# Attention scores from rounded and residual parts of the turned queries and keys

## The diff under test

The scores use fp32r operands. After the turning, ScalarE copies `qT` and `kT` into rounded parts `qT_hi` and `kT_hi` (one instruction of 128x1024 each, behind slices 20 and 28), and VectorE subtracts to get `qT_lo` and `kT_lo` (the same size, behind the same slices). For each head TensorE takes three products for the lower 128 query rows with all 256 keys, and three for the upper 128 rows with the first 128 keys. The scores stand after slice 27 instead of 26.

```diff
--- before.py
+++ after.py
@@ -81,7 +81,8 @@
 OUT0_LAST = (19, 21, 23, 31)
 OUT0_EVICT = (23, 25, 27)
 TURN_Q, TURN_K = 15, 24
-SCORES_AT = 26
+SCORES_AT = 27
+SPLIT_Q, SPLIT_K = 20, 28
 TURN_P, VALUES_AT, GATE_ROWS_AT, TURN_U, SPLIT_U = 2, 4, 7, 8, 13
 DW_ROWS = TAPS * KT // 4
 
@@ -134,6 +135,10 @@
         rope_t = at("rope_t", Dr + 8 * KB, [P, MT, NCOL])
         qT = at("qT", Dr + 12 * KB, [P, G, SEQ])
         kT = at("kT", Dr + 16 * KB, [P, G, SEQ])
+        qT_hi = at("qT_hi", Dr + 26 * KB, [P, G, SEQ], f32r)
+        qT_lo = at("qT_lo", Dr + 12 * KB, [P, G, SEQ], f32r)
+        kT_hi = at("kT_hi", Dr + 8 * KB, [P, G, SEQ], f32r)
+        kT_lo = at("kT_lo", Dr + 16 * KB, [P, G, SEQ], f32r)
         probs = at("probs", Dr + 20 * KB, [P, G, 3 * P])
         junk0 = at("junk0", Dr + 12 * KB, [P, NCOL])
         y0 = at("y0", Dr, [P, MT, D])
@@ -217,6 +222,8 @@
         rms_ready = sem("rms_ready")
         rope_step = sem("rope_step")
         qT_ready, kT_ready = sem("qT_ready"), sem("kT_ready")
+        qhi_ready, khi_ready = sem("qhi_ready"), sem("khi_ready")
+        qlo_ready, klo_ready = sem("qlo_ready"), sem("klo_ready")
         s_done = sem("s_done")
         max_ready = sem("max_ready")
         negmax_ready = sem("negmax_ready")
@@ -581,11 +588,12 @@
             def scores(g, h):
 
                 s = X[h]
-                nc.tensor.matmul(s[:, P:2 * P], qT[:, h, P:SEQ], kT[:, h, 0:P], start=True, stop=True)
-
-                nc.tensor.matmul(s[:, 0:P], qT[:, h, 0:P], kT[:, h, 0:P], start=True, stop=True)
-                nc.tensor.matmul(s[:, 2 * P:3 * P], qT[:, h, P:SEQ], kT[:, h, P:SEQ], start=True, stop=True
-                                 ).then_inc(s_done, 1)
+                for rows, keys, out in ((slice(P, SEQ), slice(0, SEQ), slice(P, 3 * P)),
+                                        (slice(0, P), slice(0, P), slice(0, P))):
+                    nc.tensor.matmul(s[:, out], qT_hi[:, h, rows], kT_hi[:, h, keys], start=True, stop=False)
+                    nc.tensor.matmul(s[:, out], qT_hi[:, h, rows], kT_lo[:, h, keys], start=False, stop=False)
+                    last = nc.tensor.matmul(s[:, out], qT_lo[:, h, rows], kT_hi[:, h, keys], start=False, stop=True)
+                last.then_inc(s_done, 1)
 
             def values(g):
                 pe.wait_ge(pT_ready, G * (g + 1))
@@ -619,8 +627,8 @@
                             pe.wait_ge(vec_ready, 2)
                         else:
                             pe.wait_ge(u_ready, g)
-                        pe.wait_ge(qT_ready, 4 * (g + 1))
-                        pe.wait_ge(kT_ready, 4 * (g + 1))
+                        pe.wait_ge(qlo_ready, g + 1)
+                        pe.wait_ge(klo_ready, g + 1)
                         for h in range(G):
                             scores(g, h)
 
@@ -914,9 +922,18 @@
                                                 scale=SCALE, accum_out=row_sum[:, h, m:m + 1])
                 last.then_inc(p_ready, 1)
 
+            def turned_high(hi, turned, ready, g, done):
+
+                act.wait_ge(ready, 4 * (g + 1))
+                nc.scalar.activation(hi[:], turned[:], ACT.Copy).then_inc(done, 1)
+
             def group(g, first):
                 for s in range(SLICES + LEAD if first else 0, 4 * SLICES):
                     high(S_QKVZ, g, 32, s)
+                    if s == SPLIT_Q:
+                        turned_high(qT_hi, qT, qT_ready, g, qhi_ready)
+                    if s == SPLIT_K:
+                        turned_high(kT_hi, kT, kT_ready, g, khi_ready)
                     if not first:
                         group_end(s, g - 1)
                     if s == 12 and first:
@@ -1252,6 +1269,11 @@
                 nc.vector.tensor_scalar(neg_max[:, h], row_max[:, h], -SCALE, None, ALU.mult
                                         ).then_inc(negmax_ready, 1)
 
+            def turned_low(lo, turned, hi, ready, g, done):
+
+                dve.wait_ge(ready, g + 1)
+                nc.vector.tensor_tensor(lo[:], turned[:], hi[:].bitcast(f32), ALU.subtract).then_inc(done, 1)
+
             def group(g, first):
                 for s in range(SLICES + LEAD if first else 0, 4 * SLICES):
                     low(S_QKVZ, g, 32, s)
@@ -1267,6 +1289,10 @@
                         if s == TURN_K:
                             dve.wait_ge(rope_step, 6 * g + 6)
                         turn(kT, k_row, s - TURN_K, kT_ready)
+                    if s == SPLIT_Q:
+                        turned_low(qT_lo, qT, qT_hi, qhi_ready, g, qlo_ready)
+                    if s == SPLIT_K:
+                        turned_low(kT_lo, kT, kT_hi, khi_ready, g, klo_ready)
                     if s in (29, 30):
                         for h in (0, 1) if s == 29 else (2, 3):
                             maxima(g, h)
```

## The program it belongs to

```python
def moba_mixer(hn, w_in, w_out):
    proj = hn @ w_in                                  # 256 x 2048 @ 2048 x 8192
    q, k, v, z = jnp.split(proj, 4, axis=-1)
    q, k, v = apply_rope(to_heads(q)), apply_rope(to_heads(k)), to_heads(v)
    o = moba_attention(q, k, v)                       # softmax(causal(q k^T * 128**-0.5)) v
    return (o * jax.nn.silu(z)) @ w_out

def reference(x, ...):
    for i in range(2):
        hn = rms_norm(x, pre_norm_g[i])
        y = moba_mixer(hn, ...) if i == 0 else conformer_mixer(hn, ...)
        x = x + rms_norm(y, post_norm_g[i])
    return x
```

## The kernel as it stood

| | |
|---|---|
| median of 3 executions | 840.91 us (840.15 to 842.2) |
| profiled execution | 840.53 us, span 838.7 us |
| TensorE matmul (PE) busy | 829.1 us, 99% |
| VectorE (DVE) busy | 713.2 us, 85% |
| ScalarE (ACT) busy | 426.4 us, 51% |
| GpSimd (POOL) busy | 342.9 us, 41% |
| granted TensorE clock | 0.998 |
| chain that ended last | PE 97%, DMA 1%, SPq 1% |
| wait of PE for a weight split of DVE | 0.3 us, once |

### Its profile

One profiled execution on the slowest core, in us unless ns is written; L12 is line 12 of the kernel. 1 busy time (PEld: TensorE's weight loads), 2 busy tenths in 40 slices (PEclk: granted clock), 3 DMA queues, 4 the chain that ended last, 5 costly groups with the idle time before them and its releaser, 6 DMA issues.

```text
span 838.7 us, 10949 instructions
## 1 busy us (share of the span) xinstructions
PE 829.1 (99%) x3807; PEld 686.5 (82%) x3807; DVE 713.2 (85%) x1234; ACT 426.4 (51%) x589; POOL 342.9 (41%) x173
## 2 busy tenths in 40 slices
PE   9999999999999999999999999999999999999996
PEld 6888888888888888888888888888888888888884
DVE  5688799988999799979847649999999999898655
ACT  6744535455444744454446574444444454574542
POOL 0343005500441004500000298888888878894001
PEclk9999999999999999999999999999999999999999
DMA  9956556656567555746555485556555646667523
GB/s 312 322 167 204 183 154 188 192 169 200 152 188 214 180 166 156 228 165 250 173 184 198 149 295 191 179 189 200 191 167 193 200 152 200 201 219 244 192 98 100
DMA packets 97945, 161.62 MB, mean 193 GB/s; under 512 B 3348, under 2 KB 38772, under 8 KB 97396
## 3 DMA queue, kind: packets, MB, share of 16 engines
q1 hardware_dynamic: 97860, 161.13, 59.4%
q10 hardware_dynamic: 48, 0.02, 0.0%
HBM read 159.04 MB, written 2.10 MB: 192 GB/s over the span
## 4 chain that ended last, share of the span: by engine, by line
PE 97%; DMA 1%; SPq 1%; DVE 0%; issue 0%; ACT 0%; DVEq 0%; POOL 0%
PE acc L460 29%; PE acc L461 29%; PE acc L462 29%; DMA raw<-in_w_in 1%; PE acc L445 1%; PE acc L447 1%; PE acc L446 1%; PE X L461 1%; PE X L460 1%; PE X L462 1%; PE X L470 1%; PE acc L779 0%; PE acc L778 0%; PE acc L780 0%; PE X L587 0%; PE X L586 0%
## 5 line engine op out<-in xcount | busy, mean ns | idle before, releaser
L807 ACT ACTIVATE w_hi<-raw 128x1024 fp32r<-128x1024 f32 x282 | 298.6, 1060 | 340.0 <-PE acc L462 326.5
L460 PE MATMUL acc<-w_hi,xT_hi 128*128 128x512 f32 x864 | 338.7, 392 | 0.3 <-DVE w_lo L1110 0.3
L462 PE MATMUL acc<-w_hi,xT_lo 128*128 128x512 f32 x864 | 336.5, 389 | 0.0
L461 PE MATMUL acc<-w_lo,xT_hi 128*128 128x512 f32 x864 | 336.3, 389 | 0.0
L1110 DVE TENSOR_TENSOR w_lo<-raw,w_hi 128x1024 fp32r<-128x1024 f32 x180 | 242.3, 1363 | 70.1 <-ACT w_hi L807 67.8
L1607 POOL TENSOR_TENSOR w_lo<-raw,w_hi 128x1024 fp32r<-128x1024 f32 x102 | 248.3, 2442 | 45.3 <-ACT w_hi L807 44.8
L462 PEld LDWEIGHTS acc<-w_hi,xT_lo 128*128 128x128 f32 x864 | 162.2, 188 | 34.0
L460 PEld LDWEIGHTS acc<-w_hi,xT_hi 128*128 128x128 f32 x864 | 162.3, 188 | 33.5 <-issue 0.5
L461 PEld LDWEIGHTS acc<-w_lo,xT_hi 128*128 128x128 f32 x864 | 162.3, 188 | 32.8
L1400 DVE SCALAR_TENSOR_TENSOR X<-u_pad,taps,X 128x256 f32<-128x256 f32 x464 | 183.7, 480 | 3.5 <-ACT X L1020 3.5
L1570 POOL TENSOR_TENSOR small<-small 128x1 f32<-128x1 f32 (+1 forms) x7 | 4.3, 618 | 220.7 <-DVE small L1327 122.9
(11 more groups left out here) (165 smaller groups left out, 798.6 us busy)
## 6 DMA issues: line engine op xcount, KB each, us to landing
raw<-in_w_in SPq DMA_DIRECT2D x78, 1024.0 KB, 5.3
raw<-in_w_in SPq DMA_DIRECT2D x66, 512.0 KB, 4.5
raw<-in_w_out SPq DMA_DIRECT2D x32, 1024.0 KB, 5.1
gpost<-in_post_g SPq DMA_DIRECT2D x2, 1024.0 KB, 5.8
brow<-in_b_in SPq DMA_DIRECT2D x1, 2048.0 KB, 10.2
out<-xrow SPq DMA_DIRECT2D x6, 256.0 KB, 2.7
xrow<-in_x SPq DMA_DIRECT2D x4, 256.0 KB, 5.8
raw<-in_w_in SPq DMA_DIRECT2D x4, 256.0 KB, 4.7
```

What stands on the lines that cost most here:

```text
L460: nc.tensor.matmul(a, hi[:, k, rows], w_hi[:, slot, i], start=(k == 0), stop=False)
L461: nc.tensor.matmul(a, hi[:, k, rows], w_lo[:, slot, i], start=False, stop=False)
L462: last = nc.tensor.matmul(a, lo[:, k, rows], w_hi[:, slot, i], start=False, stop=(k == KT - 1 or n == pause))
L807: nc.scalar.activation(w_hi[:, slot], raw[:, u % LOADS, 2 * half:2 * half + 2], ACT.Copy).then_inc(hi_ready[slot], 1)
```

## Expected

The prediction took TensorE to bound the kernel: score products gain nothing (2.7 us per group again), and waits for VectorE add 1 to 2 us in all, giving 842.4 us, range 839.6 to 848.2 us.

## On the chip

The kernel now needs 0.99% more time.

The kernel after took 848.57 us (848.44 to 849.51), the kernel before 841.5 us (median of four executions); the ratio is 1.0099 with a 95% interval of 1.0087 to 1.0111. So it is slower by about 1%, and 0.4 us above the upper end of the stated range.

What follows compares the result with a forecast made beforehand.

Steps and rivals of the forecast that it cites:

- The score products cost the same, 0.11 us for a narrow one: TensorE's score products: 12 of 256 columns and 12 of 128 per group sum to 2.7 us again, nothing gained.
- a floor from loading weights: Narrow fp32r score products on TensorE: taken to step by 0.11 us like float32 instructions, as loading weights sets a minimum.
- The rival with a narrow product at 0.22 us: Score products: a narrow fp32r one costs what a float32 pair does; 48 add 5.3 us, with waits 847.5 us; chance 0.38.
- TensorE is bound by VectorE's lead at slice 21, with 1.7 us of slack: Slice 21 before the scores: split ends near 159.3 us, TensorE takes the slice at 161.03 us, 1.7 us of slack.
- The delay there is 1.2 to 1.9 us, so the waits are 0.2 to 0.6 us: At slice 21: each added subtraction costs 1.2 to 1.9 us, so waits per group are 0.2 to 0.6 us, 1 to 2 us in all.
- The shift after the scores is absorbed by VectorE's idle time: After the scores: VectorE's idle 2.05 us absorbs the shift from the added subtractions.
- The keys' subtraction ends just before the scores: Before the scores: VectorE's last subtraction ends near 179.9 us, TensorE reaches the scores at 180.07 us.

## Looking back

### Why the prediction was wrong

**The main cause.** The change made the kernel slower by 1% (841.5 to 848.57 us), because the added subtraction for the queries, behind slice 20 of each group, pushed VectorE's split of the next weights, those of slice 21, under a long GpSimd instruction (the last add of the rotation of the keys, 128x1024 elements, 3.25 us). The split is itself a subtraction, of the rounded weights from the weights. TensorE, which was otherwise never idle there, waited 1.54 us for it in each of groups 2 to 4. A wait moves the next products by 1.8 us, the restart included (slice 21 starts 1.69 us late, and its second product another 0.11 us); three of them make 5.4 us of the 8.1 us by which the span grew. The kernel before with nothing but ScalarE's copy and VectorE's subtraction for the queries added took 846.27 us (840.85 us without them) and showed the same waits. The changed kernel with both subtractions left out and ScalarE's copies kept took 842.44 us, and with the query parts made three slices later 842.72 us, both without those waits.

**Where the rest went.** Standing after slice 27 instead of 26, the scores come later, and with them the maxima, the exponentials and the turning of the probabilities; TensorE then waits 0.3 us for these in three places, 1.6 us with the restarts. Moving the float32 scores of the kernel before by one slice and doing nothing else took it to 842.81 us, by a ratio of 1.0024, the same as the whole change with the query parts made three slices later. The score products add 4 times 0.08 us, and the profiled execution had 0.5 us more of a wait for a weight split at 21 us, ahead of all that was changed (0.76 us against 0.28 us; none to 0.64 us in the altered kernels; its cause is open). 5.4, 1.6, 0.3 and 0.5 make 7.8 of the 8.1 us.

Step by step:

- *The score products cost the same, 0.11 us for a narrow one.* This held nearly. The products of the scores of one group took 2.75 us against 2.67 us: 256-column products step by about 0.12 us, and three of 128 columns take 0.29 us, 0.10 us each. The reason given for the narrow ones, a floor from loading weights, is not shown by any run. The rival with a narrow product at 0.22 us, which would have led to 847.5 us, is refuted; that its time was nearer to the measured one is chance.
- *TensorE is bound by VectorE's lead at slice 21, with 1.7 us of slack.* The right place, and the right slack: in the kernel before the split of slice 21 ended at 159.33 us, and TensorE began the slice at 161.03 us. The end was right in part by luck, since it was reckoned as three mean splits of 1.88 us, and the three took 1.22, 2.32 and 2.30 us.
- *The delay there is 1.2 to 1.9 us, so the waits are 0.2 to 0.6 us.* This is the step that failed. The delay was about 3.35 us (1.7 us of slack, and 1.65 us by which the split ended after TensorE could have begun): 2.2 us for the subtraction, and 1.1 us more because the split behind it took 3.41 us in place of 2.30 us. The wait was 1.54 us, in three of the four groups. Nor do 0.2 to 0.6 us follow from the prediction's own terms: 1.2 to 1.9 us of delay against 1.7 us of slack leave 0.2 us at most. The prediction had taken a mean of six splits (11.29 us over six, 1.88 us) where the six were of very different lengths: asked for one at a time, the timeline shows 3.41 us for the one that met GpSimd's 128x1024 add and about 1.2 or 2.3 us for the others. With a mean, an added instruction only shifts what follows. In truth it also changed which of VectorE's instructions met the long add. Before, it was the split of slice 22, with 1.1 us to spare even so; after, the split of slice 21, which had lost most of its slack to the subtraction already. With the add cut to 128x8 elements and the subtraction left in place, the split took 1.22 us, the waits were gone, and the changed kernel took 842.89 us. The first group agrees, though VectorE was also further ahead there: the subtraction was present, the add met the split of slice 23 (3.42 us) instead, the split of slice 21 ended 2.9 us before TensorE began that slice, and there was no wait.
- *The shift after the scores is absorbed by VectorE's idle time.* This failed in a smaller size. The prediction asked whether the next splits would be ready, and they were. The idle 2.05 us that it named absorbed nothing: VectorE waits there for a rounded part that ScalarE makes behind its exponentials, which wait for the maxima, so this stretch moved with the scores and was again 2.05 us long. The prediction did not follow the probabilities, which had been ready 0.6 us before TensorE wanted them and, with the scores moved by one slice and nothing else changed, came about 1.1 us later against the slices, for a wait of 0.43 us.
- *The keys' subtraction ends just before the scores.* No wait for it is seen: VectorE finished it at 179.97 us, and TensorE, itself delayed, reached the scores at 182.48 us. With the query parts made three slices later there is no such wait either.

**What makes the split long.** In the traces around slice 21 a VectorE subtraction that starts while a GpSimd instruction runs ends about 1.1 us behind that instruction's end, however long that had still to go: the split of slice 21 at 163.25 us against 162.17 us for the add, the query subtraction at 159.92 us against 158.84 us for the multiplication ahead of it, and in the kernel before the split of slice 22 at 162.67 us against 161.58 us. The Trainium skill, SBUF — State Buffer, section "SBUF: two separate sides", states it as an exclusive lock: of a VectorE instruction with two SBUF inputs and a GpSimd instruction that reads SBUF, the one that starts first has the shared ports for its whole length, and the other is blocked. By that rule the split, which could start at 159.84 us, runs only from the add's end; the trace agrees, with 1.1 us behind that end where the same split takes 1.22 us by itself. The blocked time counts as VectorE's busy time (the 3.41 us are one busy instruction), so neither a busy share nor a wait shows it. It goes the other way as well: the keys' add started at 158.92 us, 1.0 us before the end of the query subtraction (159.92 us), and cut to 8 columns it still took 1.07 us, ending 0.08 us behind that subtraction. So about 1 us of its 3.25 us is time in which GpSimd was held up itself; that is an estimate from these two runs.

### What to carry to other kernels

When an instruction is added to an engine that runs in order and shares something with another engine, don't cost it by the mean of its neighbours: list them one at a time, with the other engine's instructions beside them, and ask which one will now meet the longest of these and how much slack that one has. A late start of a stage has a price of its own at the far end; follow its results to the last place that wants them. Where the slack is short, try another place for the added work before giving it up: three slices later took the ratio from 1.0099 to 1.0024, though what was left was still 0.24% slower than the kernel before.

### What was not expected of the hardware

An fp32r product of 128x128 by 128 columns is hardly cheaper than one instruction of a float32 product of the same size: three took 0.29 us, 0.10 us each, and a float32 product of two instructions 0.22 us, 0.11 us each. So three one-pass products in place of one float32 product of this width cost more than it does (0.29 us against 0.22 us), and only the joining of two tiles to 256 columns (0.40 us for three such products with the step into them, against 0.45 us for two float32 products) brought the sum back to 0.69 us for a head, against 0.67 us. A subtraction of 128x1024 float32 elements on VectorE took 1.21 us alone, 2.30 us and 3.41 us beside GpSimd, three lengths of the same instruction within 10 us of one timeline.
